# The last down projection by token halves, with the final norm begun inside it

### Which function is being tuned?

```python
def _rmsnorm(x, g):
    xf = x.astype(jnp.float32)
    return xf * lax.rsqrt(jnp.mean(xf * xf, axis=-1, keepdims=True) + EPS) * g.astype(jnp.float32)

def _layer(x, c, ...):
    ...
    ffn = jnp.einsum('bsf,fd->bsd', jax.nn.gelu(act) * lin, w_down)   # D_FF = 2816
    return x + gate2 * ffn

def _encoder(x, ...):
    ...
    return _rmsnorm(x, g_final).astype(x.dtype)
```

### What was edited?

The last group's down projection goes by token half: rows 0 to 7 are the first half, rows 8 to 15 the second, in four banks in turn. The first four tiles (first half) are turned ahead of rows 10, 11, 14 and 15; ScalarE squares the first two there, VectorE scales them behind rows 13 and 14. The other four are turned behind the last row. In the swap ScalarE squares all tiles ahead of the fourth modulation and of split 1; VectorE lets norm_scale run one block ahead of norm_low. GpSimd takes the inverse root per tile instead of per pair. Stores are issued from SyncE instead of ScalarE. The gain row is loaded earlier, and some buffers have new addresses.

```diff
+Y_SLOT = (1, 0, 1, 0, 1, 2, 3, 0)
+Y_ROWS = (10, 11, 14, 15)
...
+            if n == GROUPS - 1:
+                return down_done.at(where, 2 * n * KC + KC + (i // 2) * 4 + 4)
...
+            def store_y(where):
+                for t in range(TT):
+                    sp.wait_ge(*y_scaled.at(where, t + 1))
+                    source = y_sb[:, t % Y_RING, :] if where[0] == "swap" else y_last[:, t, :]
+                    sp.dma_start(y[where[1] * S + t * P:where[1] * S + (t + 1) * P, :],
+                                 source).then_inc(y_out[t % Y_RING].sem, 16)
...
                         mix_block(where, i)
+                        if seq and pr == 0 and i == 1:
+                            store_y(("swap", 0, 0))
...
+            last = ("last", 1, 0)
+            store_y(last)
+            for t in range(Y_RING):
+                sp.wait_ge(*y_out[t].at(last, 16 * len(range(t, TT, Y_RING))))
...
+            def down_row(where, g, row, half, d, w, first):
+                seq = where[1]
+                r = 2 * g * KC + row
+                bank = 4 + r % 4
+                if r >= 4:
+                    pe.wait_ge(*res_done.at(where, r - 3))
+                elif r == 0:
+                    pe.wait_ge(*side_tap[0].at(where, 4))
+                elif r == 2:
+                    pe.wait_ge(*side_tap[1].at(where, 4))
+                for j in range(2):
+                    if first:
+                        pe.wait_ge(*alo_done.at(where, 2 * g + j + 1))
+                    high, low = a_of(seq, 2 * g + j)
+                    for n, (a, b) in enumerate(((w[j][0], high), (w[j][1], high), (w[j][0], low))):
+                        ins = pe.matmul(ps_row[:, half_of(bank)], a[:, d * P:(d + 1) * P], b[:, half_of(half)],
+                                        start=j == 0 and n == 0, stop=j == 1 and n == 2)
+                ins.then_inc(down_done.sem, 1)
             def down(where, g):
-                seq = where[1]
                 for dh in range(2):
                     w = [weight_piece(where, ("down", g, 2 * dh + j)) for j in range(2)]
                     for d, half in itertools.product(range(4), range(2)):
-                        r = 2 * (g * KC + dh * 4 + d) + half
-                        slot, cols = 2 + r // 2 % 2, slice(half * HALF, (half + 1) * HALF)
-                        if seq == 0 and g >= GROUPS - 2:
-                            ahead_of_swap(g, r - 2 * g * KC)
-                        if r >= 4:
-                            pe.wait_ge(*res_done.at(where, r - 3))
-                        elif r == 0:
-                            pe.wait_ge(*side_tap[0].at(where, 4))
-                        elif r == 2:
-                            pe.wait_ge(*side_tap[1].at(where, 4))
-                        for j in range(2):
-                            if dh == 0 and d == 0:
-                                pe.wait_ge(*alo_done.at(where, 2 * g + j + 1))
-                            high, low = a_of(seq, 2 * g + j)
-                            for n, (a, b) in enumerate(((w[j][0], high), (w[j][1], high), (w[j][0], low))):
-                                ins = pe.matmul(ps[:, slot, cols], a[:, d * P:(d + 1) * P], b[:, cols],
-                                                start=j == 0 and n == 0, stop=j == 1 and n == 2)
-                        ins.then_inc(down_done.sem, 1)
+                        row = 2 * (dh * 4 + d) + half
+                        if where[1] == 0 and g == GROUPS - 2:
+                            ahead_of_swap(g, row)
+                        down_row(where, g, row, half, d, w, dh == 0 and d == 0)
+            def last_down(where):
+                g = GROUPS - 1
+                end = ("last", 1, 0) if where[1] else ("swap", 0, 0)
+                for half, dh in itertools.product(range(2), range(2)):
+                    w = [weight_piece(where, ("down", g, 2 * dh + j)) for j in range(2)]
+                    for d in range(4):
+                        row = 8 * half + 4 * dh + d
+                        if where[1] == 0:
+                            ahead_of_swap(g, row)
+                        if row in Y_ROWS:
+                            t = Y_ROWS.index(row)
+                            pe.wait_ge(*res_done.at(where, 2 * g * KC + 8))
+                            if t == 1 and where[1] == 0:
+                                pe.wait_ge(*rrow_done.at(end, 1))
+                            if t >= 2:
+                                pe.wait_ge(*y_scaled.at(end, t - 1))
+                            turn_y(end, t)
+                        down_row(where, g, row, half, d, w, row == 0)
+            def turn_rest(end):
+                pe.wait_ge(*res_done.at(end, 0))
+                for t in range(4, TT):
+                    if t in (4, 7):
+                        pe.wait_ge(*y_scaled.at(end, {4: 3, 7: 4}[t]))
+                    turn_y(end, t)
...
-                    for step, ready in (("Y0", res_done.at(pre, 0)), ("Y1", res_done.at(pre, 0)),
-                                        ("Y2", res_done.at(pre, 0)), ("Y3", rrow_done.at(pre, 1)),
-                                        ("Y4", y_scaled.at(pre, 1)), ("Y5", y_scaled.at(pre, 2)),
-                                        ("Y6", y_scaled.at(pre, 3)), ("Y7", y_scaled.at(pre, 4))):
-                        pe.wait_ge(*ready)
-                        turn_y(pre, int(step[1]))
+                    turn_rest(pre)
...
                     swap = ("swap", 0, 0)
-                    act.wait_ge(*down_done.at(swap, 0))
+                    for t in range(2, TT):
+                        square_y(swap, t)
+                    act.wait_ge(*y_squared.at(swap, TT))
+                    modulate_piece(swap, 1, 0, 8, 3)
                     split(("mix", 1, 0), 1)
-                    square_y(swap, 0)
-                    square_y(swap, 1)
-                    modulate_piece(swap, 1, 0, 8, 3)
-                    square_y(swap, 2)
-                    square_y(swap, 3)
-                    store_y(swap, 0)
-                    store_y(swap, 1)
-                    modulate_piece(swap, 1, 0, 8, 4)
-                    square_y(swap, 4)
-                    square_y(swap, 5)
-                    store_y(swap, 2)
-                    store_y(swap, 3)
-                    modulate_piece(swap, 1, 0, 8, 5)
-                    square_y(swap, 6)
-                    square_y(swap, 7)
-                    store_y(swap, 4)
-                    store_y(swap, 5)
-                    for i in range(6, len(pieces)):
-                        modulate_piece(swap, 1, 0, 8, i)
-                    store_y(swap, 6)
-                    store_y(swap, 7)
+                    for k in range(3, KC):
+                        modulate_piece(swap, 1, 0, 8, k + 1)
                 for pr in range(PAIRS):
                     where = ("mix", seq, pr)
+                    if seq and pr == 0:
+                        act.wait_ge(*y_scaled.at(swap, TT))
...
+                act.wait_ge(*down_done.at(where, 2 * KC * (GROUPS - 1)))
+                act.dma_start(g_row[:, :], g_final.partition_broadcast(P)).then_inc(g_row_in.sem, 16)
                 if seq == 0:
+                    swap = ("swap", 0, 0)
                     split(("mix", 1, 0), 0)
-                    evac(("swap", 0, 0), "R1", rrow[1][:, :], rrow_done)
-                    for i in range(3):
-                        modulate_piece(("swap", 0, 0), 1, 0, 8, i)
-                act.wait_ge(*down_done.at(where, 2 * (KC * (GROUPS - 1) + 4)))
-                act.dma_start(g_row[:, :], g_final.partition_broadcast(P)).then_inc(g_row_in.sem, 16)
+                    evac(swap, "R1", rrow[1][:, :], rrow_done)
+                    modulate_piece(swap, 1, 0, 8, 0)
+                    modulate_piece(swap, 1, 0, 8, 1)
+                    square_y(swap, 0)
+                    square_y(swap, 1)
+                    modulate_piece(swap, 1, 0, 8, 2)
             last = ("last", 1, 0)
             for t in range(TT):
                 square_y(last, t)
-                if t >= 3:
-                    store_y(last, t - 3)
-            for t in range(TT - 3, TT):
-                store_y(last, t)
-            for t in range(Y_RING):
-                act.wait_ge(*y_out[t].at(last, 16 * len(range(t, TT, Y_RING))))
...
+            def rstd_of_y(where, t):
+                pool.wait_ge(*y_squared.at(where, t + 1))
+                pool.tensor_scalar(y_ms[:, t:t + 1], y_ms[:, t:t + 1], EPS, None, ALU.add).then_inc(y_eps.sem, 1)
+                pool.wait_ge(*y_eps.at(where, t + 1))
+                inverse_root(y_rstd[:, t:t + 1], y_ms[:, t:t + 1]).then_inc(y_rstd_done.sem, 1)
...
-                    dve.wait_ge(*g_row_in.at(swap, 0))
-                    scale_y(swap, 0)
-                    scale_y(swap, 1)
-                    norm_low(swap, 1, 3)
-                    norm_scale(swap, 1, rrow[1][:, :], 4)
                     scale_y(swap, 2)
                     scale_y(swap, 3)
```

(116 more changed lines are left out.)

### What does the profiler show before the change?

How to read it: one execution, slowest core, us unless ns; L and a number is a source line. 1 busy time by engine, 2 the same in 40 slices (tenths; PEclk the granted TensorE clock), 3 DMA queues, 4 the chain that set the end, 5 groups by cost and what they waited for, 6 DMA issues and landing times. The chain is left out here.

```text
span 2802.4 us, 31860 instructions
## 1 busy us (share of the span) xinstructions
PE 2733.0 (98%) x12703; PEld 2225.4 (79%) x12703; DVE 1767.0 (63%) x2196; ACT 831.9 (30%) x1089; POOL 1111.6 (40%) x704
## 2 busy tenths in 40 slices
PE   6999999999999999999989999999999999999998
PEld 4687788888778888888778888888877788888876
DVE  4553635545877777666766545373768776677766
ACT  5111111111543333333551111111136333333332
POOL 1212122222356666566421221222233666666662
PEclk8999999999999999999999999999999999999999
DMA  6403211120111121111231110202101111111211
GB/s 255 140 25 107 105 46 48 38 63 23 45 45 46 53 68 46 46 54 52 91 113 48 45 49 26 60 31 70 38 23 51 55 45 46 60 45 60 62 38 76
DMA packets 204756, 170.56 MB, mean 61 GB/s; under 512 B 8369, under 2 KB 181697, under 8 KB 201537
## 3 DMA queue, kind: packets, MB, share of 16 engines
q1 hardware_dynamic: 199713, 150.69, 17.2%
q10 hardware_dynamic: 4896, 17.83, 1.6%
HBM read 160.10 MB, written 8.39 MB: 60 GB/s over the span
## 5 line engine op out<-in xcount | busy, mean ns | idle before, releaser
L1565 POOL TENSOR_TENSOR f_w<-f_raw,f_w 128x512 fp32r<-128x512 f32 x376 | 544.0, 1460 | 533.0 <-ACT f_w L1205 532.3
L661 PE MATMUL ps<-hc_hi,f_w 128*128 128x512 f32 x2240 | 691.9, 390 | 1.5 <-DVE u_sb L1761 1.5
L1541 POOL TENSOR_TENSOR w_split<-w_raw,w_split 128x1024 fp32r<-128x1024 f32 x104 | 254.0, 2445 | 864.4 <-ACT w_split L1118 864.4
L625 PE MATMUL ps<-h_hi,w_split 128*128 128x512 f32 x1792 | 501.6, 395 | 0.0
L661 PEld LDWEIGHTS ps<-hc_hi,f_w 128*128 128x128 f32 x2240 | 418.6, 188 | 94.0 <-DVE u_sb L1761 6.4
L825 PE MATMUL ps<-a_split,f_w 128*128 128x512 f32 x1920 | 450.9, 392 | 11.7 <-DVE xT L1815 9.1
L825 PEld LDWEIGHTS ps<-a_split,f_w 128*128 128x128 f32 x1920 | 356.7, 188 | 99.8 <-DVE xT L1815 23.0
L661 PE MATMUL ps<-hc_lo,f_w 128*128 128x512 f32 x1120 | 435.8, 389 | 0.0
L625 PEld LDWEIGHTS ps<-h_hi,w_split 128*128 128x128 f32 x1792 | 332.6, 188 | 84.2 <-issue 17.6
L1205 ACT ACTIVATE f_w<-f_raw 128x512 fp32r<-128x512 f32 x376 | 226.1, 623 | 448.1 <-PE ps L825 207.5
L992 PE MATMUL ps<-w_split,h_hi 128*128 128x512 f32 x1024 | 319.0, 393 | 7.6 <-DVE h_lo L1680 5.5
(11 more groups left out here) (207 smaller groups left out, 3310.5 us busy)
## 6 DMA issues: line engine op xcount, KB each, us to landing
f_raw<-in_w_up SPq DMA_DIRECT2D x168, 256.0 KB, 3.2
w_raw<-in_w_in SPq DMA_DIRECT2D x56, 512.0 KB, 3.9
f_raw<-in_w_down SPq DMA_DIRECT2D x88, 256.0 KB, 3.2
ada_late<-in_w_ada SPq DMA_DIRECT2D x16, 1024.0 KB, 7.1
xin<-in_x ACTq DMA_DIRECT2D x16, 512.0 KB, 8.1
ada<-in_w_ada SPq DMA_DIRECT2D x8, 1024.0 KB, 8.9
w_raw<-in_w_in SPq DMA_DIRECT2D x64, 128.0 KB, 2.4
w_raw<-in_w_in SPq DMA_DIRECT2D x32, 256.0 KB, 3.1
```

What stands on the lines that cost most here:

```text
L625: ins = pe.matmul(ps[:, slot, b * HALF:(b + 1) * HALF], w[:, w_slot, col:col + P], a[:, k, b * HALF:(b + 1) * HALF], start=first and n == ...
L661: ins = pe.matmul(ps_row[:, half_of(PRODUCT_BANK[i])], a[:, cols], b, start=k == 0 and n == 0, stop=k == KQ - 1 and n == 2)
L1541: pool.tensor_tensor(w_lo[:, ws, :], w_raw[:, i % 2, :], w_hi[:, ws, :].bitcast(F32), ALU.subtract).then_inc(lo_done.sem, 1)
L1565: pool.tensor_tensor(piece_slot(q)[:, 1, :], piece_raw(q), piece_slot(q)[:, 0, :].bitcast(F32), ALU.subtract).then_inc(piece_lo.sem, 1)
```

### How fast was the old version?

| | us |
|---|---|
| median of three runs | 2797.4 |
| the profiled execution's own time | 2804.21 |
| its span in the trace | 2802.4 |
| TensorE matmul busy | 2733.0 (98%) |
| VectorE busy | 1767.0 (63%) |
| GpSimd busy | 1111.6 (40%) |
| ScalarE busy | 831.9 (30%) |
| last down projection's last residual begins, second sequence | 2782.05 |
| transposes of the tiles begin, behind the first sequence | 1424.39 |
| next projection's first matmul, second sequence | 1441.27 |

### Did it help?

About level: a run takes 0.23% more time than it did.

| | before | after |
|---|---|---|
| median us (ten runs each) | 2797.4 (2794.97 to 2800.25) | 2804.57 (2801.72 to 2806.47) |
| ratio, 95% interval | | 1.0023 (1.0015 to 1.0031) |
| profiled execution's own time, span | 2804.21, 2802.4 | 2805.2, 2803.4 |

The kernel became 7.2 us slower (difference of the medians, which alone give a ratio of 1.0026). The two spans differ by only 1.0 us, because the profiled execution of before, 6.8 us above its kernel's median, lost time ahead of the change: its first sequence's last down projection gave row 0 to VectorE at 1401.42 us, that of after at 1395.17. So the traces are compared by two stretches that begin at marks of the work: the middle, from the start of row 0's residual in the first sequence's last down projection to that of the second's, and the end, from there to the end of the span.

A forecast was written before the change was run, and what follows sets the result against it. The prediction took one serial chain behind the down projection's last row, between the sequences and at the end, as the bound. About 3 us at the end plus -1 to +2.5 between gave 0.5 to 6, likeliest 3: 2800.5 us, range 2793.5 to 2806.

The forecast's parts named there:

- Two waits of about 2.05 us inside the last down projection: Ahead of rows 14 and 15, TensorE stands about 0.8 for the residual plus 1.25 for one scaling each: 4.1 us in all.
- The last row 8 us later: Last down projection: with four transposes of 0.93 us moved in and 4.1 us of waits, its last row ends 8 us later.
- The end 1.5 us longer at full clock, about 3 with the falling clock: Kernel end: about 10.5 us against 17 left behind the last row; 1.5 us slower at full clock, about 3 with clock falling.
- clock term: Kernel end: clock falls as in the old tail, whose second 32 transposes took 5.62 instead of 3.71; about 3 us, not 1.5.
- The sum's bounds, 0.5 to 6 us: Whole kernel: the end and the part between the sequences together make it 0.5 to 6 us slower, the likeliest 3.
- Behind the first sequence -1 to +2.5 us: Between the sequences: last scaling at about 1444 to 1446 against 1446.98, next projection's fifth step gated near 1464 to 1467.
- this would again gate the projection's fifth step: Between the sequences: split 2 and its remainder, behind five modulations, gate the fifth of eight steps near 1464 to 1467; before 1464.7.
- Stores from SyncE do not bound: Stores: SyncE's stores take queue work from ScalarE, which doesn't bound; no size given.
- The way to the other side, 2791 us: Whole kernel: half-clock stretches shrink as waits split into 2 us pieces, next projection 4 us forward; 2791 us; chance of faster 0.14.

### Why was the prediction right in its direction and too small in its size?

The measured outcome, 7.2 us slower, has one main cause: tiles 2 and 3 are turned ahead of rows 14 and 15, and each waits for a scaling that VectorE issues only behind the residual of the row just finished. In the second sequence's last down projection TensorE stood 2.13 and 2.12 us for that, and its granted clock fell from 1.00 to a mean of 0.72 from the first wait to the last four tiles; the first sequence's has waits of 2.46 and 2.13 for the same reason. With only those two scalings issued sooner (by two rows at the end, by one row behind the first sequence, where one remainder on VectorE changes places with them) the whole kernel took 2792.76 us instead of 2804.57, and its last stretch, from the residual of row 0 of that down projection to the end, 37.42 us instead of 46.47 (40.75 before the change). Filling the waits with matmuls that serve nothing, which keeps the clock at 1.00 up to the last four tiles, gave 42.02: of the 9.05 us about half, 4.45, is the clock and the other 4.60 the waits themselves.

Point by point:

- Two waits of about 2.05 us inside the last down projection: right; the trace has 2.13 and 2.12 at the end, with the residual of 0.75 and a scaling of 1.28 in them.
- The last row 8 us later: too small. Row 15's residual came 10.8 us later (31.22 us behind row 0's, before 20.40), since tile 2 took 1.49 us, row 14 2.90 and row 15 2.63, where at full clock a tile takes 1.03 and a row 1.62 in the same timeline.
- The end 1.5 us longer at full clock, about 3 with the falling clock: this is the step that failed, by the size of its clock term. The prediction let the clock fall only at the last four tiles, as in the old tail. It fell within the rows already, in tile 2 right behind the first wait, and the end grew by 5.72; the clock's fall alone cost 4.45 there, where the prediction had put about 1.5. The sum's bounds, 0.5 to 6 us, therefore ended below the measured 7.2, and the middle of the forecast, 2800.5, 4.1 us below 2804.57, inside the range given.
- Behind the first sequence -1 to +2.5 us: the path was right, the size a little too small. From the residual of row 0 of the first sequence's last down projection to that of the second's, 1361.76 us after and 1360.23 before, the growth is 1.53; but that is 2.96 up to the end of the next projection less 1.43 in unchanged work behind it, which the prediction did not have, so that the number's place in the range is luck. The last scaling came 1.9 us sooner, where 1 to 3 was forecast. It was argued that the modulations would hold up the split of weight block 2 and that this would again gate the projection's fifth step. Before the change TensorE had no wait there; after it the trace has one of 2.86 us, and a clock of 0.67 for 5.14 us behind it. With that split moved ahead of the last three modulations both were gone and the stretch to the projection's end 4.76 us shorter.
- Stores from SyncE do not bound: right at the end; 3.18 us lie between the last scaling and the end, before 3.23.
- The way to the other side, 2791 us by a clock that holds and modulations that run ahead: it did not come about as the kernel stands, but with the two scalings issued sooner the kernel reached 2792.76 us, 0.9979 (0.9970 to 0.9988) of before, which took 2798.41 in the runs beside it. Working by token half was not what cost the time; the place of two VectorE instructions was.

Behind the first sequence the loss has the same two parts. With the two scalings sooner the stretch from row 0's residual to the end of the next projection fell by 5.31 us, from 110.15 to 104.84, while the wait of 2.9 us for the weight block remained. With the waits filled it fell by 1.72, which is the clock; of the other 3.59, 3.39 is what the waits inside the rows became shorter by (2.46 and 2.13 before, 1.20 and none then). Why the unchanged work behind that stretch took 1251.51 to 1253.61 us from kernel to kernel stays open: there is one trace of each.

### What carries over to other kernels?

When work that needs a consumer's release is put inside a stream of matmuls, follow the release back through the consumer's own queue: here a scaling placed behind the newest residual made each transpose wait for the row just computed, though the root it needed had been ready 4.9 us before the scaling began (2772.14 against 2777.07). Price such a wait twice: its length, and what TensorE's clock may then take from the work behind it, which was as much again at the end of this kernel (4.45 us beside 4.60) and about half as much behind its first sequence (1.72 beside 3.59). Moving the tail of a phase forward pays only up to the next thing that stands in line; a weight split at the end of ScalarE's queue made TensorE wait 2.86 us and cost 4.76 with the clock's fall behind the wait, more than the 1.9 us by which the last scaling had come sooner. Compare stretches that end right behind the change: here a longer one, up to the second sequence's last down projection, grew by 1.53 us where the part that the change rearranges grew by 2.96.

### What did the runs show of the hardware that was not expected?

In the second sequence's last down projection the granted clock fell from 1.00 (2.4 GHz) to the lower level of 0.50 (1.2 GHz), although no single wait in the end was longer than 2.13 us; TensorE had worked 19.43 of 19.45 us, stood 2.13, worked 4.0, stood 2.12, worked 3.5 and stood 2.13. Windows of the changed kernel, from row 14 to the second wait's end, then row 15:

```profile
2779.64:2782.57 2.93, 2.89 (x8) 1.79 (x6) 0.00 (x0) 1.11 (x2) 0.79 (x2) 0.53 0.28 115
2782.57:2784.66 2.09, 0.00 (x1) 0.03 (x1) 1.94 (x2) 0.00 (x0) 0.00 (x0) 1.00 0.00 0
2785.48:2788.15 2.67, 2.63 (x9) 1.58 (x7) 0.00 (x1) 1.11 (x2) 0.79 (x2) 0.56 0.43 176
```

It fell in tile 2, behind a single wait, was back at 1.00 in the second wait, and fell again in row 15. With the same waits filled by matmuls it stayed at 1.00 through the rows. The Trainium skill, "TensorE: Matmul & The Clock Gate", in its section "A second HAM failure mode: psum-queue depth-cycling", tells of a kernel whose short, frequent idle times between groups of matmuls make the clock swing between its two levels; this trace agrees in the swing, 0.53, 1.00 and 0.56 in these windows, though its first fall came behind one wait alone.

The length of a wait alone did not decide it. Behind the first sequence TensorE stood 2.46 us ahead of tile 2, and tile 2 and row 14 took 1.06 and 1.64 us, as at 1.00; only behind the next wait, of 2.13, tile 3 and row 15 took 1.52 and 2.87. With the two scalings issued sooner a wait of 2.13 us ahead of the last 32 transposes left them at 3.68 us, the time at 1.00. What decided it was not tested.

A VectorE multiplication of 128x1024 that took 1.22 us elsewhere took 3.43 at 1443.57, while GpSimd ran a subtraction of 2.49 from 1443.42 on. In the kernel with weight block 2 split sooner a second multiplication was as slow, beside the subtraction that had moved there:

```profile
1453.43 3.44 DVE L1696 TENSOR_TENSOR tn<-xT,rrow 128x1024 f32<-128x1024 f32 x1
```

```profile
1453.28 2.51 POOL L1566 TENSOR_TENSOR w_split<-w_raw,w_split 128x1024 fp32r<-128x1024 f32 x1 [4.52 <-ACT w_split L1163]
```

Both long ones, 3.43 and 3.44, begin within 0.2 us of a GpSimd subtraction's start and end about one ordinary duration behind its end. By the Trainium skill, "SBUF — State Buffer", section "Who interferes with whom", a VectorE instruction with two inputs in SBUF contends with a GpSimd instruction that reads SBUF, since its second input comes through a read interface that the two share under an exclusive lock, and issue order decides which one blocks. The trace agrees: the multiplication, which began second, ends about 1.1 us behind the subtraction's end. It lies in the chain of modulations ahead of the split of weight block 2, where ScalarE stood 1.42 us for it in the changed kernel; no run here took it out of that chain.
